# Attention heads in pairs, constant matmuls in TensorE's waits, and three smaller moves in a two-block transformer kernel

### Which function is being tuned?

```python
def conv_module(h, w_in, b_in, w_dw, b_dw, g_n, b_n, w_out, b_out):
    a, g = jnp.split(h @ w_in + b_in, 2, axis=-1)
    u = a * jax.nn.sigmoid(g)
    u = lax.conv_general_dilated(
        u, w_dw[:, None, :], window_strides=(1,), padding=[(CONV_K - 1, 0)],
        dimension_numbers=("NWC", "WIO", "NWC"),
        feature_group_count=u.shape[-1]) + b_dw
    u = jax.nn.silu(layer_norm(u, g_n, b_n))
    return u @ w_out + b_out
...
        x = layer_norm(ALPHA * x + (1.0 + g1[:, None, :]) * out, ln_g[l, 0], ln_b[l, 0])
        h = x * (1.0 + sc2[:, None, :]) + sh2[:, None, :]
        if l % 2 == 0:
            f = swiglu(h, ffn_w13[l // 2], ffn_w2[l // 2])
        else:
            f = moe_swiglu(h, router_w[l // 2], router_b[l // 2], moe_w13[l // 2], moe_w2[l // 2])
        x = layer_norm(ALPHA * x + (1.0 + g2[:, None, :]) * f, ln_g[l, 1], ln_b[l, 1])
...
    scores = jnp.einsum("bcqhd,bckhd->bhcqk", q, kb).astype(jnp.float32) * (HEAD_DIM_2 ** -0.5)
...
    scores = jnp.where(valid[None, None, :, None, :], scores + bias[None, :, None], NEG_INF_2)
    prob = jax.nn.softmax(scores, axis=-1).astype(v.dtype)
    out = jnp.einsum("bhcqk,bckhd->bcqhd", prob, vb)
```

### What does the change do?

- Attention: TensorE takes the heads two at a time. The scores of both heads (one reads partitions 0 to 63, the other 64 to 127) are issued in turns, then six transposes, then the values of both heads (written to partitions 0 to 63 and 64 to 127) in turns. The buffer of probabilities has four places, not three.
- `keep_busy` multiplies the identity by the constant matrix n times into a bank that is free. It stands in every `ln_stats` between mean and variance (6 times), and at thirteen places before or behind a layer norm or a projection (16 to 28 times).
- Convolution: of the first of TensorE's three blocks, 17 taps stay there and 14 go to VectorE, behind its own blocks.
- Second mixture: the tokens are written in their plain order, and the gather's weight loads read them with a stride of four elements, where before the writes had the stride.
- At the end of the feed-forward part ScalarE and VectorE split one unit less ahead.

```diff
-        pr = sb("pr", [P, 3, 3 * P])
+        pr = sb("pr", [P, 4, 3 * P])
...
-            bank_o = {}
-            for i in range(heads + 3):
-                if i < heads:
-                    h = i
-                    b = take(pe, f"{name} s {h}")
-                    k, r = h // 2, slice(64 * (h % 2), 64 * (h % 2) + 64)
-                    pe.eng.wait_ge(*T.at(f"{name} qT {k // 2}"))
-                    pe.eng.wait_ge(*T.at(f"{name} kT {k // 2}"))
-                    mm(b[:, 0:P], Q[r, k, 0:P], K[r, k, 0:P], start=True, stop=True)
-                    mm(b[:, P:3 * P], Q[r, k, P:S], K[r, k, :], start=True, stop=True).then_inc(pe.tick(f"mm {name} s {h}"), 1)
-                if between:
-                    between(i)
-                if 2 <= i < heads + 2:
-                    h = i - 2
+            pairs = heads // 2
+            half = lambda h: (h // 2, slice(64 * (h % 2), 64 * (h % 2) + 64))
+
+            def scores(j):
+                b = [take(pe, f"{name} s {2 * j + n}") for n in range(2)]
+                pe.eng.wait_ge(*T.at(f"{name} qT {j // 2}"))
+                pe.eng.wait_ge(*T.at(f"{name} kT {j // 2}"))
+                for n in range(2):
+                    k, r = half(2 * j + n)
+                    mm(b[n][:, 0:P], Q[r, k, 0:P], K[r, k, 0:P], start=True, stop=True)
+                for n in range(2):
+                    k, r = half(2 * j + n)
+                    mm(b[n][:, P:3 * P], Q[r, k, P:S], K[r, k, :], start=True, stop=True)\
+                        .then_inc(pe.tick(f"mm {name} s {2 * j + n}"), 1)
+
+            def turned(j):
+                for h in (2 * j, 2 * j + 1):
                     b = take(pe, f"{name} pT {h}", "B")
                     pe.eng.wait_ge(*T.at(f"{name} p {h}"))
                     for c in range(3):
-                        last = nc.tensor.transpose(b[:, c * P:(c + 1) * P], pr[:, h % 3, c * P:(c + 1) * P],
+                        last = nc.tensor.transpose(b[:, c * P:(c + 1) * P], pr[:, h % 4, c * P:(c + 1) * P],
                                                    ident[:, :])
                     last.then_inc(pe.tick(f"mm {name} pT {h}"), 1)
-                if i >= 3:
-                    h = i - 3
-                    k, r = h // 2, slice(64 * (h % 2), 64 * (h % 2) + 64)
-                    if h % 2 == 0:
-                        bank_o[k] = take(pe, f"{name} o {k}", "C")
-                    b = bank_o[k]
-                    pe.eng.wait_ge(*T.at(f"{name} pT {h}"))
-                    pe.eng.wait_ge(*T.at(f"{name} v"))
-                    hs = slice(64 * h, 64 * h + 64)
-
-                    mm(b[r, 0:S], V[:, 0, hs], prT[:, h % 3, 0:2 * P], start=True, stop=False,
+
+            def values(j):
+                b = take(pe, f"{name} o {j}", "C")
+                pe.eng.wait_ge(*T.at(f"{name} v"))
+                for n in range(2):
+                    pe.eng.wait_ge(*T.at(f"{name} pT {2 * j + n}"))
+                for n in range(2):
+                    h = 2 * j + n
+                    mm(b[half(h)[1], 0:S], V[:, 0, 64 * h:64 * h + 64], prT[:, h % 3, 0:2 * P], start=True, stop=False,
                        skip_group_check=True)
-                    mm(b[r, P:S], V[:, 1, hs], prT[:, h % 3, 2 * P:3 * P], start=False, stop=True,
-                               skip_group_check=True).then_inc(pe.tick(f"mm {name} o {h}"), 1)
-
-
-
-
+                for n in range(2):
+                    h = 2 * j + n
+                    mm(b[half(h)[1], P:S], V[:, 1, 64 * h:64 * h + 64], prT[:, h % 3, 2 * P:3 * P], start=False,
+                       stop=True, skip_group_check=True).then_inc(pe.tick(f"mm {name} o {h}"), 1)
+
+            for j in range(pairs + 2):
+                if j < pairs:
+                    scores(j)
+                if between:
+                    between(2 * j)
+                    between(2 * j + 1)
+                if 1 <= j <= pairs:
+                    turned(j - 1)
+                if j >= 2:
+                    values(j - 2)
...
+            return [t[:, :, 256 * j:256 * j + 256] for t in both] + [b]
+
+        def tok_block(m, t, kk):
+
             if m.G == 1:
-                return [t[:, :, 256 * j:256 * j + 256] for t in both] + [b]
-            h, q = 512 * (j // 2), slice(64 * (j % 2), 64 * (j % 2) + 64)
-            return [t[:, :, h:h + 512].rearrange("p a (k q) -> p a q k", k=4)[:, :, q, :] for t in both] + \
-                [b.rearrange("p a (q k) -> p a q k", k=4)]
+                return t[:, kk * P:(kk + 1) * P]
+            h = 512 * (kk // 4)
+            return t[:, h:h + 512].rearrange("p (q k) -> p k q", k=4)[:, kk % 4, :]
...
-                    last = mm(o, tok[part == "lo"][:, a, kk * P:(kk + 1) * P], psel[:, a, 512 * hf:512 * hf + 512],
+                    last = mm(o, tok_block(m, tok[part == "lo"][:, a, :], kk), psel[:, a, 512 * hf:512 * hf + 512],
...
-        pe_taps = [(k, i) for k in pe_blocks for i in range(TAPS)]
+        SHARED, ON_PE = KT - PE_BLOCKS, 17
+        pe_taps = [(k, i) for k in pe_blocks for i in range(ON_PE if k == SHARED else TAPS)]
+        last_tap = lambda k: ON_PE - 1 if k == SHARED else TAPS - 1
...
-            for _ in range(6):
+            for _ in range(5):
...
-                if i >= 3 and (i - 3) % 2 == 1:
-                    k = (i - 3) // 2
+                if i >= 5 and (i - 5) % 2 == 0:
+                    k = (i - 5) // 2
...
-                    if h >= 3:
-                        dve.eng.wait_ge(*T.at(f"mm {name} pT {h - 3}"))
-                    b, sm = ps(f"{name} s {h}"), small[:, h % 3, :]
+                    if h >= 4:
+                        dve.eng.wait_ge(*T.at(f"mm {name} pT {h - 4}"))
+                    b, sm = ps(f"{name} s {h}"), small[:, h % 4, :]
...
-            def ln_stats(name, z):
-
+            def keep_busy(n, group="A"):
+
+                b = GROUPS[group][T.rot.get(group, 0) % len(GROUPS[group])]
+                if T.occupant.get(b):
+                    pe.eng.wait_ge(*T.at("ev " + T.occupant[b]))
+                for _ in range(n):
+                    mm(bank[b][:, 0:P], ident[:, :], means[:, :], start=True, stop=True)
+
+            pe.keep_busy = keep_busy
+
+            def ln_stats(name, z, before=0, behind=0):
+
+                pe.eng.wait_ge(*T.at("means"))
+                if before:
+                    keep_busy(before)
                 b = take(pe, "ln " + name)
-                pe.eng.wait_ge(*T.at("means"))
                 for k in range(KT):
                     pe.eng.wait_ge(*T.at(f"z {name} {k}"))
                     last = mm(b[:, 0:S], means[:, :], z[:, k, :], start=(k == 0), stop=(k == KT - 1))
                 last.then_inc(pe.tick(f"mm mean {name}"), 1)
+                keep_busy(6)
                 b = take(pe, "lv " + name)
                 for k in range(KT):
                     pe.eng.wait_ge(*T.at(f"square {name} {k // 2}"))
                     last = mm(b[:, 0:S], means[:, :], tC[:, k, :], start=(k == 0), stop=(k == KT - 1))
                 last.then_inc(pe.tick(f"mm var {name}"), 1)
+                if behind:
+                    keep_busy(behind)
...
             turn_row(first)
+            keep_busy(28, "C")
...
                 adaptive(2, j, None)
+            keep_busy(20, "C")
...
-            ln_stats("ln1", tA)
+            ln_stats("ln1", tA, 18, 20)
...
-            ln_stats("ln2", tA)
+            ln_stats("ln2", tA, 0, 16)
...
-            ln_stats("ln3", tA)
+            ln_stats("ln3", tA, 26, 16)
...
-            ln_stats("ln4", tA)
+            ln_stats("ln4", tA, 0, 20)
...
+            keep_busy(18)
             pe.eng.wait_ge(*T.at("Hh mix"))
...
-            ln_stats("ln5", tA)
+            ln_stats("ln5", tA, 0, 16)
...
-            ln_stats("ln6", tA)
+            ln_stats("ln6", tA, 18, 0)
...
+            keep_busy(16)
             for j in range(4):
                 columns(("pg", j), f"pg {j}", Hh, Hl, None if j else "ple")
...
-            ln_stats("ln7", tA)
+            ln_stats("ln7", tA, 0, 16)
...
-            split_hi(act, at_unit[("ffn2", NP - 1)] + 3)
+            split_hi(act, at_unit[("ffn2", NP - 1)] + 2)
...
+            dve.eng.wait_ge(*T.at(f"ev dw {SHARED}"))
+            for i in range(ON_PE, TAPS):
+                stt(tA[:, SHARED, :], uT[:, SHARED, i:i + S], col("conv_dw_w", SHARED, i), tA[:, SHARED, :],
+                    ALU.mult, ALU.add).then_inc(dve.tick(f"z conv {SHARED}"), 1)
+                dve.eng.wait_ge(*dve.own())
...
-            split_lo(dve, at_unit[("ffn2", NP - 1)] + 3)
+            split_lo(dve, at_unit[("ffn2", NP - 1)] + 2)
```

More of the change, by code:

```diff
@@ L284, in block_pair @@
         alibi = sb("alibi", [P, 3 * P])
-        pr = sb("pr", [P, 3, 3 * P])
+        pr = sb("pr", [P, 4, 3 * P])
         prT = sb("prT", [P, 3, 3 * P])
-        small = sb("small", [P, 3, 6])
+        small = sb("small", [P, 4, 6])
         ones = sb("ones", [P, P])
@@ L1701, in conv_act @@
                     row_out(0, which // 2)
```

(29 more changed lines are left out.)

### What does the profiler show before the change?

How to read it: one execution, slowest core, us unless ns; L and a number is a source line. 1 busy time by engine, 2 the same in 40 slices (tenths; PEclk the granted TensorE clock), 3 DMA queues, 4 the chain that set the end, 5 groups by cost and what they waited for, 6 DMA issues and landing times.

```text
span 2496.2 us, 35200 instructions
## 1 busy us (share of the span) xinstructions
PE 2269.5 (91%) x14178; PEld 1936.6 (78%) x14178; DVE 1726.6 (69%) x1706; ACT 1370.3 (55%) x1273; POOL 93.4 (4%) x154
## 2 busy tenths in 40 slices
PE   4997999799799999999999999987995886999986
PEld 2966899795788888888888888876975785888876
DVE  1764444635578888888888888855446447899954
ACT  2225333435367777777777777753443234677743
POOL 8300000001000000000000000000000000000000
PEclk7998999899799999999999999998987887999988
DMA  8665765348259999999999999977620131899930
GB/s 261 198 204 175 238 233 187 113 152 281 91 203 368 379 372 370 371 371 371 370 373 370 370 371 367 375 226 101 192 64 2 36 135 46 306 371 374 371 137 18
DMA packets 339250, 618.72 MB, mean 248 GB/s; under 512 B 24609, under 2 KB 165154, under 8 KB 339087
## 3 DMA queue, kind: packets, MB, share of 16 engines
q1 hardware_dynamic: 339086, 616.43, 70.7%
HBM read 614.26 MB, written 1.05 MB: 246 GB/s over the span
## 4 chain that ended last, share of the span: by engine, by line
PE 88%; DVE 6%; ACT 2%; issue 2%; SPq 1%; DMA 1%; DVEq 0%; POOL 0%; ACTq 0%; POOLq 0%
PE bank L1146 11%; PE bank L1147 11%; PE bank L1148 11%; PE bank L2045 6%; PE bank L2046 6%; PE bank L2047 6%; PE bank L1178 5%; PE bank L1180 5%; PE bank L1176 5%; PE bank L2082 2%; PE bank L2155 2%; PE bank L2116 1%; PE bank L1119 1%; PE bank L2111 1%; PE bank L1156 1%
## 5 line engine op out<-in xcount | busy, mean ns | idle before, releaser
L1351 DVE TENSOR_TENSOR ring_lo<-ring_raw,ring_hi 128x2048 fp32r<-128x2048 f32 x432 | 988.1, 2291 | 140.1 <-ACT ring_hi L1261 139.5
L1261 ACT ACTIVATE ring_hi<-ring_raw 128x2048 fp32r<-128x2048 f32 x432 | 827.8, 1920 | 289.2 <-PE bank L1148 181.4
L1146 PE MATMUL bank<-ring_hi,xg_hi 128*128 128x512 f32 x1152 | 458.0, 398 | 2.1 <-DVE xg_lo L1451 2.1
L1147 PE MATMUL bank<-ring_hi,xg_lo 128*128 128x512 f32 x1152 | 451.0, 391 | 0.0
L1148 PE MATMUL bank<-ring_lo,xg_hi 128*128 128x512 f32 x1152 | 450.7, 391 | 0.0
L2045 PE MATMUL bank<-Hh,ring_hi 128*128 128x256 f32 x1048 | 307.2, 293 | 56.3 <-DVE ring_lo L454 23.0
L454 DVE TENSOR_TENSOR ring_lo<-ring_raw,ring_hi 128x2048 fp32r<-128x2048 f32 (+1 forms) x96 | 218.0, 2282 | 188.3 <-ACT ring_hi L436 165.1
L2046 PE MATMUL bank<-Hl,ring_hi 128*128 128x256 f32 x1048 | 303.9, 290 | 0.0
L2047 PE MATMUL bank<-Hh,ring_lo 128*128 128x256 f32 x1048 | 303.6, 290 | 0.0
L2045 PEld LDWEIGHTS bank<-Hh,ring_hi 128*128 128x128 f32 x1048 | 209.0, 199 | 59.6 <-issue 48.5
L1146 PEld LDWEIGHTS bank<-ring_hi,xg_hi 128*128 128x128 f32 x1152 | 217.5, 189 | 48.0 <-ACT xg_hi L1304 2.9
(11 more groups left out here) (475 smaller groups left out, 2764.3 us busy)
## 6 DMA issues: line engine op xcount, KB each, us to landing
ring_raw<-in_moe_w SPq DMA_DIRECT2D x672, 512.0 KB, 5.2
ring_raw<-in_ada_w SPq DMA_DIRECT2D x96, 512.0 KB, 5.9
ring_raw<-in_ffn_w SPq DMA_DIRECT2D x66, 512.0 KB, 4.9
ring_raw<-in_exp_gate SPq DMA_DIRECT2D x64, 512.0 KB, 4.8
ring_raw<-in_exp_up SPq DMA_DIRECT2D x64, 512.0 KB, 4.7
ring_raw<-in_exp_down SPq DMA_DIRECT2D x64, 512.0 KB, 4.7
ring_raw<-in_w_in SPq DMA_DIRECT2D x42, 512.0 KB, 4.9
ring_raw<-in_conv_in_w SPq DMA_DIRECT2D x16, 512.0 KB, 8.4
```

The source lines that it names most:

```text
L1146: mm(o, xg_hi[:, g, kk, :], wh(k), start=(kk == 0), stop=False)
L1147: mm(o, xg_lo[:, g, kk, :], wh(k), start=False, stop=False)
L1261: run(ring_hi[:, s, :], ring_raw[:, n % RAW, :], ACT.Copy).then_inc(T.sem("hi_done"), 1)
L1351: tt(ring_lo[:, s, :], ring_raw[:, n % RAW, :], ring_hi[:, s, :].bitcast(F32), ALU.subtract).then_inc(T.sem("lo_done"), 1)
```

### What were the times without the change?

| what | before |
|---|---|
| time, median of 3 | 2499.9 us |
| the profiled execution's own time | 2497.89 us |
| its span | 2496.2 us |
| TensorE busy | 2269.5 us (91%) |
| VectorE busy | 1726.6 us (69%) |
| ScalarE busy | 1370.3 us (55%) |
| granted TensorE clock, mean | 0.941 |
| DMA, mean over the span | 248 GB/s |
| chain that ended last: TensorE's share | 88% |

### What did the forecast say?

Between the mixtures one dependent chain, mostly over TensorE's ordered queue, sets the time. Constants 26 us, attentions 5 and 3, taps 3, split 2 and token writes 1 make 40 us: 2461 us, 8 times in 10 between 2446 and 2480.

### What happened to the run time?

Faster: a run takes 1.5% less time than it did.

The changed kernel takes 2462.75 us (median of 4 runs, 2458.7 to 2466.16), the kernel before 2499.2 us beside it. The ratio is 0.9854, with a 95% interval of 0.9834 to 0.9873: 36.5 us less.

What follows compares the result with a forecast made beforehand.

Steps and rivals of the forecast that it cites:

- the constants: Constant matmuls in the waits around norms, routers and projections hold TensorE's clock: some 36 us on paper, counted as 26 us.
- the attentions: Two heads on different array halves overlap: 5 us in the second attention, until VectorE limits, and 3 us in the first.
- 3 us in the first attention, where streamed weights also hold the pace: First attention: overlapping two heads on different array halves was counted at only 3 us, because streamed weights also hold the pace.
- three means: Layer norms: constant matmuls in the waits ahead of three means hold the clock, saving about 3.1 us each.
- a general discount: Over all constants: VectorE and ScalarE take part of the some 36 us back, so 26 us were counted.
- the first router: One of two routers whose 32 matmuls at half clock (6.97 us) constants would speed up: 7 us at both together.
- The two variances: Layer norms: constant matmuls holding the clock would save 3.3 us over two variances.
- way to end slower: Constants queue ahead of waiting work and pairs make VectorE wait: about 300 add 62 us, 2556 us; chance of slower 0.03.
- The fourth mean: Layer norm: constant matmuls holding the clock would save 2 us at a fourth mean.
- The split: One split less ahead of the feed-forward's evictions gives 2 us.
- Taps and token layout: Convolution: fourteen taps fewer on TensorE save 3.3 us, counted as 3 us; plain token writes give 1 us.
- the price of a tap: Convolution: one tap on TensorE was priced at 2.79/12 = 0.23 us, so fourteen fewer save 3.3 us.

### Why the total came out, and the terms did not

The forecast was 2461 us from a sum of 40 us (2499.9 - 40 is 2459.9); 2462.75 us and 36.5 us were measured. The direction and the list of causes held. The terms did not: the constants were forecast 16 us too high, the attentions 7 us too low, and the rest (11.2 us in the kernel without constants and pairs) 5 us too low. That they covered each other is luck. By the 95% intervals of the measured ratios, each worth below that compares two kernels is good to about 6 us.

- **Main cause: neighbouring matmuls of two heads overlap on TensorE.** The attentions were forecast at 5 + 3 = 8 us. With both put back to head by head the kernel took 2477.76 us, so the pairs are worth 15.0 us. With the two heads of a pair only set apart (same buffers, same work) it took 2474.68 us, so 11.9 us are what the neighbourhood is worth. Most of that is overlap in scores and values: the scores of two heads took 0.86 us, those of one 0.85 us, the values 0.80 and 0.79 us. The Trainium skill's page "TensorE: Matmul & The Clock Gate", section "Part 3: Packing small matmuls — row/col tiling", says that matmuls on different row groups run concurrently. The trace agrees, with the 0.86 us for two heads' scores.
- **The step that failed there** was "3 us in the first attention, where streamed weights also hold the pace". They didn't: without pairs TensorE went back to back, 7.13 us for two heads, and the pairs cut that to 5.22 us. Eight rounds would give 15.3 us, and 12.1 us came out between the first scores and the output projection. In the second attention 5 us were forecast and the trace has 6.2 us; there VectorE became the limit, as forecast (TensorE waits 1.27 us for it in a pair).
- **The constants were mis-sized: 26 us forecast, 9.7 us measured.** Without them the kernel took 2472.48 us; added to a kernel without pairs they bring 10.9 us. That they hold the clock was right at three means (6.59, 6.51 and 6.57 us became 3.73, 3.71 and 3.71 us) and at the projection behind the recurrence (2.0 us, forecast about 2). The step that failed was to take the slow half of every slow TensorE stretch as a gain, less a general discount, without looking for what came next in each place. At the first router, 3.5 us were counted for logits that VectorE doesn't pick up before it has done 2.67 us of affine work and 4.49 us of splits: 12.86 us from the reciprocal to the pickup, before and after. At the second router 0.8 us came out, less than traces of the same program differ by. The two variances counted at 3.3 us stayed at 5.39 us each: behind the six constants TensorE idled 4.0 us more, and at the first of them the clock was 0.50 from 177 to 180 us. The first projection of the recurrent layer, counted at about 2 us, stayed slow in its first 4 us (clock 0.50 and 0.66); from the norm ahead of it to the next scores 0.4 us were gained with constants and 0.3 us without.
- **A part of the way to end slower came true.** The forecast named it: constants queue ahead of work that is already there. At the norm behind the feed-forward part they do: the means start 4.14 us after the last matmul with constants and 1.76 us without, a loss of 2.4 us. The fourth mean, for which 2 us were counted to the constants, was in truth the split's: with one split less the means ran at full clock without any constant (3.69 us, not 5.49). The price that the forecast set on this way, 0.21 us a constant and 62 us for 300, was that of one record at half clock; a constant is two records, so it should have been some 124 us.
- **The split** was forecast at 2 us; putting it back cost 1.8 us, a number that the noise doesn't separate from 0. The trace has 6.0 us gained at the norm and losses behind it.
- **Taps and token layout** were forecast at 3 + 1 us. Alone they measure 9.5 us (2490.45 us). The step that failed is the price of a tap: 2.79 us were divided by 12, the records, but they are six taps, so a tap is 0.47 us and fourteen are 6.5 us of TensorE, not 3.3 us. The trace of that run accounts for 6.5 us in all: 1.7 us are lost at the start, then it gains 1.7 + 2.8 = 4.5 us from the first convolution matmul to the norm there, 1.3 us by the plain token writes (2.40 us after, 3.71 before), 2.1 us from the second mixture's gather on, and 0.2 us in between. The rest is the distance between profiled executions and medians, and stays open.

### What carries over to other kernels?

Where matmuls use half of the array's rows or columns, put two that use different halves next to each other: here two heads' scores cost what one head's did, and it was the neighbourhood that did it, not the buffers. Price a faster stretch at the place where its result is picked up: count what that engine has ahead of it in its own order. When you take a price from a row, count how many records one piece of work makes. Constant matmuls paid here where TensorE stood idle until the work came; where one split less shortened that wait, they became the wait themselves.

### What did the runs show of the hardware that was not expected?

- The granted clock fell from 1.00 to 0.50 while TensorE was busy with the first router's eight-column matmuls (32 records; 4.00 us busy in the stretch from 640 to 644 us, clock 0.65). The second attention ran at half clock for most of its length, before with TensorE busy 4.00 us of every 4 from 1830 to 1850 us (clock 0.50), and after with 3.70 us of 4 from 1810 to 1814 us (clock 0.50).
- With the matmuls of a pair written one head after the other, the trace still shows both 128-column score matmuls ahead of both 256-column ones. The Trainium skill's page "TensorE: Matmul & The Clock Gate", section "Part 3: Packing small matmuls — row/col tiling", says that matmuls start in program order; the records of this run differ, and whether the engine or the build turned them was not tried.
- The gather of the second mixture took 18.20, 18.09, 18.34 and 18.30 us in four kernels with constants (the changed one, that without pairs, that with the heads set apart, that with another order inside a pair) and 17.04, 17.28 and 16.95 us in three without (no constants, neither constants nor pairs, and that with the split put back); before it took 17.53 us. The cause is open.
- Kernels with constants spread more: the runs of each lie within 7.5 us (changed), 7.5 us (without pairs), 11.3 us (other order inside a pair) and 3.4 us (heads set apart), of those without within 2.6, 2.2 and 2.5 us. The cause is open.
